# Two-layer decoder trunk on eight cores: the first MLP product of blocks 2 to 7 as seven products of halves

## The chip, the cores and the metric

The kernel runs on the 8 cores of one Trainium2 chip; every core does the same work on its own prompt and sample sequences and exchanges nothing with the others. The metric is the device time of the slowest core in microseconds, the median over the runs.

## The reference, cut to what matters

Each of two layers has a mixer and a channel MLP; the change is in the MLPs.

```python
def channel_mlp(h, w1, w2):          # w1 (1024, 4096), w2 (4096, 1024)
    a = jax.nn.relu(h @ w1)
    return (a * a) @ w2
...
    h = modulate(x, norm_g[i, 1], sh2, sc2)
    x = x + g2 * channel_mlp(h, mlp_w1[i], mlp_w2[i])
```

Per core there are 2,048 prompt tokens and 128 sample tokens. Layer 0's mixer is a windowed mean with a grouped linear map, layer 1's a gated product (gelu, layer norm, a 128 x 128 map over tokens, an output product); the modulation comes from small products with w_ada.

## The kernel before, in words

Features lie on the partitions, tokens along the free axis: `xT` (f32 residual) and `hT` (bf16 normed input) hold 8 chunks of 128 features. The tokens are cut into five groups `GR` of 384, 512, 512, 384 and 384; the last holds 256 prompt and all 128 sample tokens. The 4,096 hidden features are 8 blocks b of 512. A block needs one piece of w1 and one of w2, 1 MB each in f32, which GpSimd's queue fetches into slots of a ring (`load`, line 1958; the order is `RING`), waiting for the last reader of the slot.

The order on each engine is written out by hand; semaphores (`Signal`) tie the engines together. All five engine programs are lists of calls in the order of execution.

- `up(l, b, g, fc)` (line 493, its matmul is at line 509): 8 matmuls over the 8 chunks give 128 hidden features of the group. ScalarE's `relu` (1043) and `hid` (1049) turn the bank into relu squared in bf16. Four such calls make a block's group.
- `dn` (matmul at 529), `dn2` (542): the product with w2, 8 output chunks; VectorE's `resid` adds gate times PSUM to `xT` (1418). For the sample tokens it writes a product (1427), which `flush` adds to `xT` later (1394).
- Blocks 0 and 1 (and 6 and 7 of layer 0) are done plainly. For the others two blocks form a pair B, and the product with the pair's w2 (1,024 hidden features by 1,024 outputs) on a group is done as seven products of halves, P1 to P7 (Winograd's form of Strassen's scheme: the hidden features, the outputs and the tokens are each halved): `pr` (matmul at 588), 16 matmuls of half the group's columns a product, into banks 0 to 3, read by VectorE's `xpr` (1479). It needs sums of the hidden halves (`hidden_sums`, 1286 to 1294, on GpSimd or, where `dve_sums` says so, VectorE) and of the weight halves (`wsq`, 1466, on VectorE). The sample tokens of group 4 aren't halved; `ds` does them in 8 chains.
- `two_by_two(l)` (673) sets TensorE's order: for each (B, g) in `PAIRS[l]` the eight `up` calls are woven with the seven products of the (B, g) before it. `up` takes its banks in rotation from 4 to 7 there (`next_bank`, `rota`), as do the sample chains. VectorE follows in the order of `xpair`.
- In layer 0's paired blocks the `ada` calls (439) prepare layer 1's modulation.

## Time and profile before

| | us |
|---|---|
| median of 2 runs (1271.02 to 1271.63) | 1271.33 |
| profiled execution, span of its slowest core (core 4) | 1268.6 |
| spans of its eight cores | 1261.9 to 1268.6 |

The page describes one core of one profiled execution; the span goes from its first to its last instruction, and the runs' times are device times of whole executions, so they lie a little above it. The busy time of an engine is the union of its instructions. Weight loads (PEld) run beside matmuls (PE), and each matmul's duration includes its way through the array, so the spacing of matmuls is read from the starts in the timeline and not from their mean duration.

### The profile page before, as it was taken

To read this page: it belongs to the slowest core of one execution; us is meant where nothing else is said; L and a number is where in the kernel's file an instruction comes from. 1 tells how busy PE (TensorE), PEld (TensorE's weight loads), DVE (VectorE), ACT (ScalarE), POOL (GpSimd) and SP (SyncE) were. 2 spreads that over 40 slices of the span, in tenths; PEclk is the share of its full clock that TensorE was granted. 3 is DMA by queue.
4 is the path that set the end of the run, shared out by engine and by line. 5 is a ranking of instruction groups with operands and counts; after the bars stand their busy time and mean duration, and the time that the engine had idled before them with its cause. 6 is when DMAs were issued, how large, how long until landed. Compare 5 with 4: busy or idle time off the path is not lost.

```text
span 1268.6 us, 27673 instructions; the slowest of 8 cores (1261.9 to 1268.6 us)
## 1 busy us (share of the span) xinstructions
PE 1216.0 (96%) x9017; PEld 761.6 (60%) x9017; DVE 792.5 (62%) x1716; ACT 583.9 (46%) x1094; POOL 288.3 (23%) x254
## 2 busy tenths in 40 slices
PE   2899999999999999999999999999999999999997
PEld 0445565676786774655454445545576777677675
DVE  3487875554574463557677888675454565456687
ACT  4368543443334323365544565743344343334557
POOL 2100000122514310052333231000023242340243
PEclk9899999999999999999999999999999999999998
DMA  9999568410153258371100026414110132010016
GB/s 211 217 220 171 91 86 134 80 22 1 34 102 56 46 93 150 72 133 34 34 1 1 1 41 110 84 50 84 34 35 2 34 59 44 1 34 2 2 51 233
DMA packets 20983, 91.71 MB, mean 72 GB/s; under 512 B 2752, under 2 KB 7152, under 8 KB 12768
## 3 DMA queue, kind: packets, MB, share of 16 engines
q0 software_dynamic: 11664, 76.52, 33.0%
q1 hardware_dynamic: 8640, 13.17, 3.4%
q8 instruction: 80, 1.31, 0.4%
q14 instruction: 55, 0.45, 0.1%
q10 hardware_dynamic: 544, 0.26, 0.1%
HBM read 145.95 MB, written 11.01 MB: 124 GB/s over the span
## 4 chain that ended last, share of the span: by engine, by line
PE 83%; DVE 6%; DMA 5%; issue 3%; ACT 2%; POOL 1%; DVEq 0%; ACTq 0%; POOLq 0%
PE ps L509 35%; PE ps L588 19%; PE ps L529 12%; DMA ring<-w_pack 5%; PE ps L645 4%; PE ps L631 4%; PE ps L490 2%; PE ps L669 2%; PE ps L542 2%; DVE hT_sb L1309 1%; DVE xT_sb L1418 1%; PE ps L428 1%; PE ps L439 1%; DVE hT_sb L1328 1%; ACT hT_sb L1019 1%
## 5 line engine op out<-in xcount | busy, mean ns | idle before, releaser
L509 PE MATMUL ps<-hT_sb,ring 128*128 128x384 bf16 (+3 forms) x2112 | 422.6, 345 | 4.8 <-ACT hT_sb L1019 3.0
L1043 ACT ACTIVATE arena<-ps 128x384 bf16<-128x384 f32 (+3 forms) x324 | 170.2, 526 | 478.4 <-PE ps L509 471.3
L1479 DVE SCALAR_TENSOR_TENSOR xT_sb<-ps,modT,xT_sb 128x256 f32<-128x256 f32 (+2 forms) x672 | 247.8, 425 | 203.0 <-PE ps L588 201.6
L509 PEld LDWEIGHTS ps<-hT_sb,ring 128*128 128x128 bf16 x2112 | 202.3, 98 | 163.0 <-issue 8.0
L1418 DVE SCALAR_TENSOR_TENSOR xT_sb<-ps,modT,xT_sb 128x384 f32<-128x384 f32 (+3 forms) x296 | 182.1, 628 | 135.1 <-PE ps L529 126.9
L529 PE MATMUL ps<-arena,ring 128*128 128x384 bf16 (+3 forms) x992 | 198.1, 343 | 1.7 <-ACT arena L1043 1.1
L1049 ACT ACTIVATE arena<-arena 128x384 bf16<-128x384 bf16 (+3 forms) x324 | 181.5, 561 | 31.2 <-ACT arena L1043 3.0
L588 PE MATMUL ps<-arena,ring 128*128 128x256 bf16 (+2 forms) x1728 | 169.2, 252 | 0.7 <-DVE xT_sb L1479 0.7
L1982 POOL DMA_DIRECT2D ring<-w_pack x59 | 32.9, 561 | 576.2 <-PE ps L439 256.7
L588 PEld LDWEIGHTS ps<-arena,ring 128*128 128x128 bf16 x1728 | 146.0, 98 | 24.5 <-issue 1.6
L529 PEld LDWEIGHTS ps<-arena,ring 128*128 128x128 bf16 x992 | 95.6, 98 | 83.2 <-issue 6.1
L984 ACT ACTIVATE sq<-xT_sb 128x384 bf16<-128x384 f32 (+5 forms) x216 | 106.3, 528 | 52.6 <-DVE xT_sb L1418 31.2
L2002 POOL TENSOR_TENSOR sq<-sq 128x512 f32<-128x512 f32 (+3 forms) x77 | 89.0, 1155 | 132.4 <-ACT sq L984 126.5
L509 PE MATMUL ps<-hT_sb,arena 128*128 128x384 bf16 (+1 forms) x480 | 96.9, 347 | 0.0
L1286 POOL TENSOR_TENSOR arena<-arena 128x1024 bf16<-128x1024 bf16 (+2 forms) x19 | 33.6, 1770 | 165.4 <-ACT arena L1049 113.1
L1309 DVE TENSOR_TENSOR hT_sb<-xT_sb,rstd 128x768 bf16<-128x768 f32 (+2 forms) x48 | 44.6, 972 | 37.5 <-ACT rstd L1007 37.5
L631 PE MATMUL ps<-hT_sb,ring 128*128 128x384 bf16 (+1 forms) x320 | 64.9, 347 | 2.8 <-DVE hT_sb L1328 1.4
L509 PEld LDWEIGHTS ps<-hT_sb,arena 128*128 128x128 bf16 x480 | 46.1, 98 | 33.1
L645 PE MATMUL ps<-ring,hT_sb 128*128 128x512 bf16 x272 | 64.2, 379 | 0.0
L588 PE MATMUL ps<-arena,sq 128*128 128x192 bf16 (+2 forms) x640 | 62.7, 251 | 0.0
L669 PE MATMUL ps<-arena,ring 128*128 128x384 bf16 (+1 forms) x320 | 60.5, 347 | 0.0
L588 PEld LDWEIGHTS ps<-arena,sq 128*128 128x128 bf16 x640 | 54.3, 98 | 8.8
(130 smaller groups left out, 1077.2 us busy)
## 6 DMA issues: line engine op xcount, KB each, us to landing
ring<-w_pack POOLq DMA_DIRECT2D x59, 1024.0 KB, 10.9
xT_sb<-x_pack POOLq DMA_DIRECT2D x3, 1536.0 KB, 37.2
xT_sb<-x_pack POOLq DMA_DIRECT2D x2, 2048.0 KB, 33.6
y_pack<-xT_sb SPq DMA_DIRECT2D x8, 512.0 KB, 3.5
arena<-w_pack POOLq DMA_DIRECT2D x3, 1024.0 KB, 14.8
y_pack<-xT_sb SPq DMA_DIRECT2D x8, 384.0 KB, 2.5
ring<-w_pool POOLq DMA_DIRECT2D x1, 1024.0 KB, 31.9
y_pack<-xT_sb SPq DMA_DIRECT2D x4, 256.0 KB, 3.5
```

Source lines behind the costliest of these rows:

```text
L509: ins = pe.matmul(p[:, 0:n], pv(key, 512)[:, dc, fc * 128:(fc + 1) * 128], hT[:, dc, c0:c0 + n], start=(dc == 0), stop=(dc == 7))
L529: ins = pe.matmul(p[:, 0:w], pv(key, 1024)[:, fc, dco * 128:(dco + 1) * 128], av[:, fc, a0:a0 + w], start=(fc == 0), stop=(fc == 3))
L588: ins = pe.matmul(ps[b][:, c:c + n], W[:, fc, r * 128:(r + 1) * 128], H[:, fc, :], start=(p in OPENS and r % 2 == 0 and fc == 0), stop=(p ...
L631: ins = pe.matmul(p[:, 0:n], pv(key, 512)[:, dc, (fc % 4) * 128:(fc % 4 + 1) * 128], hT[:, dc, hb(g):hb(g) + n], start=(dc == 0), stop=(dc ...
L645: pe.matmul(p, hT[:, dc, c0:c0 + 128], pv(key, 512)[:, dc, :], start=(dc == 0), stop=False)
L669: ins = pe.matmul(p[:, 0:n], pv(key, 512)[:, cc, (dco % 4) * 128:(dco % 4 + 1) * 128], ubuf(g)[:, cc, :], start=(cc == 0), stop=(cc == 7))
L984: act.activation(out=o, in_=xT[:, dc, t0:t0 + n], func=AF.Square).then_inc(sq_d.up(tag, dc), 1)
L1043: act.activation(out=av, in_=ps[book.get(("bank", "up", l, b, g, fc), 0)][:, 0:n], func=AF.Relu).then_inc(relu_d.up(l, b, g, fc), 1)
L1049: act.activation(out=av, in_=av, func=AF.Square).then_inc(hid_d.up(l, b, g, fc), 1)
L1418: dve.scalar_tensor_tensor(out=xs, in0=p[:, 0:n], scalar=mcol(l, vG, dco), in1=xs, op0=ALU.mult, op1=ALU.add).then_inc(x_d.up(*name), 1)
L1479: dve.scalar_tensor_tensor(out=xs, in0=ps[b][:, c:c + n], scalar=mcol(l, 5, dco), in1=xs, op0=ALU.mult, op1=ALU.add).then_inc(x_d.up("pr", ...
L2002: pool.tensor_tensor(out=o, in0=fa, in1=sqf[:, 512 * si:512 * si + n], op=ALU.add).then_inc(add_d.up(tag, dc), 1)
```

## The change

The product with w1 is now done for blocks 2 to 7 of both layers as seven products too (`uq`), over halves of the 1,024 input features (c), of the block's 512 hidden features (m) and of the group's tokens (t): 8 matmuls a product, n tokens wide, n being half the group (192 or 256). Products that share terms pile up in one bank: P1, then P6, P5 and P3 on top (bank 4 or 6), and P2, P7, P4 in bank 5, P7 starting afresh. ScalarE copies P1, P1 + P6 and P7 out to f32 on the way (`keep`); VectorE adds a copy to a bank (`comb`) to give quarters 11, 22 and 21; quarter 12 is complete after P3. ScalarE then does relu and square on each quarter.

The h sums (`normed_sums`) are made by GpSimd a step ahead, the first of each layer by VectorE, and `first_sum` replaces one half of `hT` by a difference as soon as block 1 has read the group; the w1 sums (`usq`) are VectorE's, in a new buffer of six and in the piece itself. Layer 0's blocks 6 and 7 become a pair with groups in order 0 to 4, their w2 product plain but over both blocks (`dn2`). The sample chains use bank 7 alone. `hidden_sums` can be called in two parts. The ring has 6 slots instead of 7 and its order is new; the descriptor space of GpSimd's DMA queue is set to 4096. The spatial weights and masks of the mixer come in later, at another place, and some loads, `ada` calls, norm and output operations stand elsewhere in the lists. `two_by_two` and `xpair` are replaced by `both_blocks` on TensorE, ScalarE and VectorE:

```diff
@@ module level
-NRING = 7
+NRING = 6
+NUS = 6
...
@@
-    return 1 < b < (6, 8)[l]
+    return b > 1
...
@@
-PAIRS = [[(B, g) for B in range(1, 3 + l) for g in ((4, 1, 2, 0, 3) if B == 3 else (4, 0, 1, 2, 3))] for l in range(2)]
+ORDER3 = [(0, 1, 2, 3, 4), (4, 1, 2, 0, 3)]
+PAIRS = [[(B, g) for B in range(1, 4) for g in (ORDER3[l] if B == 3 else (4, 0, 1, 2, 3))] for l in range(2)]
 PRODUCTS = {"P1": (0, 0), "P2": (0, 0), "P6": (0, 1), "P5": (1, 1), "P7": (1, 1), "P3": (0, 1), "P4": (1, 0)}
...
+LIST = ("P1", "P2", "P6", "P5", "P7", "P3", "P4")
+UOPENS = ("P1", "P2", "P7")
+UCLOSES = ("P2", "P4", "P3")
+UINB = ("P2", "P7", "P4")
+QUAD = {"11": (0, 0), "12": (0, 1), "21": (1, 0), "22": (1, 1)}
...
+ADAS = {3: 4, 7: 6, 8: 8, 12: 10}
...
@@ build
+    def usum(b, i):
+
+        k = 3 * (b % 2) + {1: 0, 2: 1, 4: 2}[i]
+        return usb[:, 1024 * k:1024 * (k + 1)].rearrange("p (c f) -> p c f", f=256)
+
+    def uw(l, b, c, m):
+
+        return pv(("w1", l, b), 512)[:, 4 * c:4 * c + 4, 256 * m:256 * (m + 1)]
+
+    def ufactors(l, j, b, g, p):
+
+        if p == "P1":
+            return uw(l, b, 0, 0), hx(g, 0, 0)
+        if p == "P2":
+            return uw(l, b, 1, 0), hx(g, 1, 0)
+        if p == "P3":
+            return usum(b, 4), hx(g, 1, 1)
+        if p == "P4":
+            return uw(l, b, 1, 1), hsum(l, j, g, 4)
+        if p == "P5":
+            return usum(b, 1), hx(g, 0, 1)
+        if p == "P6":
+            return usum(b, 2), hsum(l, j, g, 2)
+        return uw(l, b, 0, 1), hsum(l, j, g, 3)
+
+    def ubank(l, j, b, p):
+
+        if p in UINB:
+            return 5
+        return 4 if b % 2 == 0 or (l, j) == (1, 14) else 6
...
@@ tensor
+        def uq(l, j, b, p):
+
+            g = PAIRS[l][j][1]
+            n, bk, key = uhalf(g), ubank(l, j, b, p), (l, b, g)
+            hs = hsp_d if j else hs_d
+            W, H = ufactors(l, j, b, g, p)
+            if p in ("P1", "P2") and held[bk] is not None:
+                was, k = held[bk]
+                pe.wait_ge(was.h, was.at(*k))
+                held[bk] = None
+            if p == "P1":
+                need_piece(("w1", l, b))
+            if p == "P6":
+                pe.wait_ge(kept_d.h, kept_d.at(*key, "P1"))
+                pe.wait_ge(us_d.h, us_d.at(l, b, 2))
+                pe.wait_ge(hs.h, hs.at(l, j, 2))
+            if p == "P7":
+                pe.wait_ge(comb_d.h, comb_d.at(*key, "11"))
+                pe.wait_ge(us_d.h, us_d.at(l, b, 3))
+                pe.wait_ge(hs.h, hs.at(l, j, 3))
+            if p == "P5":
+                pe.wait_ge(kept_d.h, kept_d.at(*key, "P6"))
+                pe.wait_ge(us_d.h, us_d.at(l, b, 1))
+                pe.wait_ge(hs_d.h, hs_d.at(l, g, "first"))
+            if p == "P4":
+                pe.wait_ge(kept_d.h, kept_d.at(*key, "P7"))
+                pe.wait_ge(hs.h, hs.at(l, j, 4))
+            if p == "P3":
+                pe.wait_ge(comb_d.h, comb_d.at(*key, "22"))
+                pe.wait_ge(us_d.h, us_d.at(l, b, 4))
+            for f in range(2):
+                for c in range(4):
+                    ins = pe.matmul(ps[bk][:, 256 * f:256 * f + n], W[:, c, f * 128:(f + 1) * 128], H[:, c, :],
+                                    start=(p in UOPENS and f == 0 and c == 0), stop=(p in UCLOSES and f == 1 and c == 3), skip_group_check=True)
+            ins.then_inc(acc.up("uq", *key, p), 1)
+            if p == "P3":
+                held[bk] = (relu_d, key + ("12",))
+            if p == "P4":
+                held[bk] = (comb_d, key + ("21",))
...
+        def aside(l, j, i):
+
+            if j and PAIRS[l][j - 1][1] == 4:
+                rota[0] = [7]
+                ds(l, PAIRS[l][j - 1][0], i)
+
+        def follow(l, j, i):
+
+            if j == 0:
+                rota[0] = [0, 1, 2, 3]
+                for d in ((0, 1) if i == 0 else (i + 1,)):
+                    dn(l, 1, 4, d)
+            elif l == 0 and j > 10:
+                rota[0] = [0, 1, 2, 3]
+                g = PAIRS[l][j - 1][1]
+                for d in ((0, 1) if i == 0 else (i + 1,)):
+                    dn2(("dn", 0, 7, g, d), x_d, 0, 3, g, d, 0, GR[g][1])
+            else:
+                pr(l, *PAIRS[l][j - 1], LIST[i])
+
+        def aside_of_first(l, j):
+
+            if l == 0 and j in ADAS:
+                rota[0] = [7, 6]
+                ada(1, ADAS[j])
+                ada(1, ADAS[j] + 1)
+
+        def both_blocks(l, j):
+
+            a = 2 * PAIRS[l][j][0]
+            b = a + 1
+            uq(l, j, a, "P1")
+            aside(l, j, 0)
+            uq(l, j, a, "P2")
+            aside(l, j, 1)
+            follow(l, j, 0)
+            uq(l, j, a, "P6")
+            aside(l, j, 2)
+            uq(l, j, a, "P7")
+            aside(l, j, 3)
+            follow(l, j, 1)
+            uq(l, j, a, "P5")
+            aside(l, j, 4)
+            uq(l, j, a, "P4")
+            aside(l, j, 5)
+            follow(l, j, 2)
+            aside_of_first(l, j)
+            if (l, j) == (1, 13):
+                stat("f4")
+            uq(l, j, a, "P3")
+            aside(l, j, 6)
+            uq(l, j, b, "P1")
+            aside(l, j, 7)
+            follow(l, j, 3)
+            if (l, j) in ((0, 13), (0, 14)):
+                stat("g%d" % (j - 13))
+            uq(l, j, b, "P2")
+            uq(l, j, b, "P6")
+            follow(l, j, 4)
+            if (l, j) == (0, 13):
+                tab()
+            uq(l, j, b, "P7")
+            uq(l, j, b, "P5")
+            follow(l, j, 5)
+            uq(l, j, b, "P4")
+            uq(l, j, b, "P3")
+            follow(l, j, 6)
+            if (l, j) == (0, 1):
+                rota[0] = [7, 4]
+                ada(1, 2)
+                ada(1, 3)
+            if (l, j) == (0, 10):
+                close_pr()
...
@@ scalar
+        def keep(l, j, b, p):
+
+            g = PAIRS[l][j][1]
...
+            act.wait_ge(acc.h, acc.at("uq", l, b, g, p))
+            if p == "P6":
+                act.wait_ge(comb_d.h, comb_d.at(l, b, g, "11"))
...
+            act.activation(out=saved(l, j, g, p), in_=uacc(l, j, b, g, p), func=AF.Copy).then_inc(kept_d.up(l, b, g, p), 1)
...
+        def ufinish(l, j, b, q):
+
+            g = PAIRS[l][j][1]
+            h = hquad(l, b, g, q)
+            act.wait_ge(comb_d.h, comb_d.at(l, b, g, q))
+            act.activation(out=h, in_=h, func=AF.Relu).then_inc(relu_d.up(l, b, g, q), 1)
+            usquare(l, j, b, q)
+
+        def both_blocks(l, j, *tags):
+
+            a = 2 * PAIRS[l][j][0]
+            b = a + 1
+
+            def squares(*dcs):
+                for tag in tags:
+                    sq(tag, *dcs)
+
+            keep(l, j, a, "P1")
+            squares(0)
+            ufinish(l, j, a, "11")
+            keep(l, j, a, "P6")
+            keep(l, j, a, "P7")
+            squares(1)
+            if (l, j) == (1, 14):
+                root("f1")
+            ufinish(l, j, a, "22")
+            squares(2)
+            if (l, j) == (1, 13):
+                root("f4")
+            ufinish(l, j, a, "21")
+            squares(3)
+            urelu(l, j, a)
+            keep(l, j, b, "P1")
+            usquare(l, j, a, "12")
+            squares(4, 5)
+            if (l, j) in ((0, 13), (0, 14)):
+                root("g%d" % (j - 13))
+            ufinish(l, j, b, "11")
+            keep(l, j, b, "P6")
+            squares(6, 7)
+            keep(l, j, b, "P7")
+            ufinish(l, j, b, "22")
+            ufinish(l, j, b, "21")
+            urelu(l, j, b)
+            usquare(l, j, b, "12")
...
@@ both engines
-        return B == 3 or (l, B, g) == (0, 2, 3)
-
-    def hidden_sums(eng, done, l, B, g):
+        return (l, B) == (1, 3) and g in (2, 0)
...
+    def normed_sums(eng, done, l, j):
...
+        eng.tensor_tensor(out=hsum(l, j, g, 2), in0=hx(g, 1, 1), in1=hx(g, 0, 1), op=ALU.subtract).then_inc(done.up(l, j, 2), 1)
...
+        eng.tensor_tensor(out=hsum(l, j, g, 3), in0=hsum(l, j, g, 2), in1=hx(g, 0, 0), op=ALU.subtract).then_inc(done.up(l, j, 3), 1)
...
+        eng.tensor_tensor(out=hsum(l, j, g, 4), in0=hx(g, 1, 0), in1=hsum(l, j, g, 2), op=ALU.subtract).then_inc(done.up(l, j, 4), 1)
...
@@ vector
+        def comb(l, j, b, q):
+
+            g = PAIRS[l][j][1]
+            p, kept = {"11": ("P2", "P1"), "22": ("P5", "P7"), "21": ("P4", "P6")}[q]
+            dve.wait_ge(acc.h, acc.at("uq", l, b, g, p))
+            dve.wait_ge(kept_d.h, kept_d.at(l, b, g, kept))
+            dve.tensor_tensor(out=hquad(l, b, g, q), in0=uacc(l, j, b, g, p), in1=saved(l, j, g, kept), op=ALU.add).then_inc(comb_d.up(l, b, g, q), 1)
+
+        def rest(l, j, i):
+
+            B, g = PAIRS[l][j - 1] if j else (0, 4)
+            two = (0, 1) if i == 0 else (i + 1,)
+            if j == 0:
+                xdn(l, 1, 4, *two)
+                if l == 0 and i in (2, 4, 6):
+                    wsq(0, 1, {2: 1, 4: 2, 6: 4}[i])
+                return
+            if l == 0 and j > 10:
+                xdn(0, 7, g, *two)
+                return
+            if g == 4 and i < 4:
+                for d in (2 * i, 2 * i + 1):
+                    resid("ds", l, 5, d, GS, l, B)
+                if i == 3:
+                    flush()
+                    if B < 3:
+                        wsq(l, B, 3)
+            xpr(l, B, g, LIST[i])
+            if g == 3 and i < 4:
+                usq(l, 2 * B + 3, i + 1)
+            if (g, B) == (3, 1) and i == 6:
+                wsq(l, 2, 1)
+                wsq(l, 2, 2)
+            if (g, B) == (4, 2) and i == 0:
+                wsq(l, 2, 4)
+            if l == 1 and (g, B) == (3, 2) and i == 6:
+                wsq(1, 3, 1)
+                wsq(1, 3, 2)
+            if l == 1 and (g, B) == (4, 3) and i in (0, 1):
+                wsq(1, 3, 4 - i)
+            if j in (4, 9) and i > 3:
+                usq(l, 2 * B + 2, *((1, 2), (3,), (4,))[i - 4])
+
+        def both_blocks(l, j):
+
+            a = 2 * PAIRS[l][j][0]
+            b = a + 1
+            if j and dve_sums(l, *PAIRS[l][j - 1]):
+                hidden_sums(dve, t_d, l, *PAIRS[l][j - 1], 1, 2, 3, 4)
...
+            comb(l, j, a, "11")
+            rest(l, j, 0)
+            rest(l, j, 1)
+            comb(l, j, a, "22")
+            comb(l, j, a, "21")
+            rest(l, j, 2)
+            if l == 0 and j in ADAS:
+                ada_all(1, ADAS[j])
+                ada_all(1, ADAS[j] + 1)
+            rest(l, j, 3)
...
+            comb(l, j, b, "11")
+            rest(l, j, 4)
...
+            if (l, j) == (1, 13):
+                y("f4", 0, 1, 2, 3)
+            comb(l, j, b, "22")
+            rest(l, j, 5)
+            if (l, j) == (1, 13):
+                y("f4", 4, 5, 6, 7)
...
+            comb(l, j, b, "21")
+            rest(l, j, 6)
...
+            if (l, j) == (0, 1):
+                ada_all(1, 2)
+                ada_all(1, 3)
...
@@ gpsimd
+        normed_sums(pool, hsp_d, 0, 1)
+        load(("ada", 1, 3))
...
+            was = PAIRS[0][j - 1]
+            if j < 11:
+                hidden_sums(pool, tp_d, 0, *was, 1, 2)
+            if j == 2:
+                load(("ada", 1, 4), ("ada", 1, 5))
+            if j == 6:
+                load(("ada", 1, 6), ("ada", 1, 7))
+            if j == 11:
+                load(("ada", 1, 10), ("ada", 1, 11))
+            if j < 11:
+                hidden_sums(pool, tp_d, 0, *was, 3, 4)
+            if j == 3:
+                load(("w1", 0, 4), ("w1", 0, 5))
+            if j == 4:
+                load(("w2", 0, 4))
+            if j == 7:
+                load(("ada", 1, 8), ("ada", 1, 9))
+            if j == 8:
+                load(("w1", 0, 6), ("w1", 0, 7))
+            if j == 9:
+                load(("w2", 0, 6))
...
+            else:
+                normed_sums(pool, hsp_d, 0, j + 1)
...
```

Left out: address helpers, the new `RING`, layer 1's load order (of the same kind as layer 0's), the last step of layer 1 written out with the same order, and the moved masks.

## Rows read from the trace of the kernel before

**Rows 1.** The page's first part: busy us, share of the span, instructions, by engine.
```profile
PE 1216.0 (96%) x9017; PEld 761.6 (60%) x9017; DVE 792.5 (62%) x1716; ACT 583.9 (46%) x1094; POOL 288.3 (23%) x254
```
**Rows 2.** Busy time by windows: window and length, then each engine, clock, DMA.
```profile
core 4: us, PE busy (x) PEld busy (x) DVE busy (x) ACT busy (x) POOL busy (x), PEclk, DMA share, GB/s
1000.00:1100.00 100.00, 100.00 (x864) 73.45 (x863) 56.70 (x148) 39.05 (x72) 33.69 (x23) 1.00 0.24 44
```
**Rows 3.** Waits of TensorE: for whom, us in total, times, longest.
```profile
PE ps L439 <- DMA ring<-w_pack: 9.8, 4, 4.1
...
PE ps L588 <- DVE xT_sb L1479: 0.7, 2, 0.4
```
**Rows 4.** TensorE's timeline, 512 and 256 columns: start, length, line, operation, count.
```profile
409.76 1.89 PE L509 MATMUL ps<-hT_sb,arena 128*128 128x512 bf16 x8
411.49 1.91 PE L588 MATMUL ps<-arena,ring 128*128 128x256 bf16 x16
413.24 1.89 PE L509 MATMUL ps<-hT_sb,arena 128*128 128x512 bf16 x8
```
**Rows 5.** TensorE's timeline, 384 and 192 columns.
```profile
457.48 1.46 PE L509 MATMUL ps<-hT_sb,ring 128*128 128x384 bf16 x8
458.78 1.48 PE L588 MATMUL ps<-arena,ring 128*128 128x192 bf16 x16
460.10 1.48 PE L588 MATMUL ps<-arena,sq 128*128 128x192 bf16 x16
```
**Rows 6.** TensorE's timeline, the wait for an ada piece; 128 columns.
```profile
498.94 0.96 PE L439 MATMUL ps<-siluT,ring 128*128 128x17 bf16 x32 [2.75 <-DMA ring<-w_pack]
...
1168.51 1.95 PE L588 MATMUL ps<-arena,ring 128*128 128x128 bf16 x32
1170.30 1.89 PE L509 MATMUL ps<-hT_sb,ring 128*128 128x512 bf16 x8
```
**Rows 7.** DMA issues of the page: count, size, median us to landing.
```profile
ring<-w_pack POOLq DMA_DIRECT2D x59, 1024.0 KB, 10.9
```
**Rows 8.** Instruction groups by shape: busy us, mean ns, idle before and its releaser.
```profile
L588 PEld LDWEIGHTS ps<-arena,ring 128*128 128x128 bf16 x1728 | 146.0, 98 | 24.5 <-issue 1.6
L1479 DVE SCALAR_TENSOR_TENSOR xT_sb<-ps,modT,xT_sb 128x256 f32<-128x256 f32 x280 | 122.1, 479 | 113.7 <-PE ps L588 113.3 <-issue 0.3
...
L1479 DVE SCALAR_TENSOR_TENSOR xT_sb<-ps,modT,xT_sb 128x192 f32<-128x192 f32 x252 | 87.9, 412 | 78.8 <-PE ps L588 78.0 <-DVE xT_sb L1479 0.5
...
L1479 DVE SCALAR_TENSOR_TENSOR xT_sb<-ps,modT,xT_sb 128x128 f32<-128x128 f32 x140 | 37.9, 343 | 10.5 <-PE ps L588 10.4
L1394 DVE TENSOR_TENSOR xT_sb<-xT_sb,arena 128x128 f32<-128x128 f32 x96 | 35.6, 382 | 0.2 <-DVE arena L1427 0.2
...
L1427 DVE TENSOR_TENSOR arena<-ps,modT 128x128 f32<-128x128 f32 x96 | 27.0, 284 | 19.3 <-PE ps L542 15.8 <-PE ps L529 1.3
...
L1636 DVE TENSOR_TENSOR arena<-ps,arena 128x384 bf16<-128x384 f32 x24 | 12.8, 545 | 0.0
...
L1466 DVE TENSOR_TENSOR ring<-ring 128x2048 bf16<-128x2048 bf16 x8 | 9.8, 1219 | 0.1
```
**Rows 9.** Timeline of TensorE and ScalarE, an up product of 384 and its reader.
```profile
231.06 1.46 PE L529 MATMUL ps<-arena,ring 128*128 128x384 bf16 x8
231.32 0.49 ACT L1043 ACTIVATE arena<-ps 128x384 bf16<-128x384 f32 x1 [1.50 <-PE ps L509]
...
231.90 0.52 ACT L1049 ACTIVATE arena<-arena 128x384 bf16<-128x384 bf16 x1
```
**Rows 10.** Instruction groups by shape: GpSimd's hidden sums.
```profile
L1286 POOL TENSOR_TENSOR arena<-arena 128x1024 bf16<-128x1024 bf16 x8 | 17.0, 2123 | 100.4 <-ACT arena L1049 100.3
...
L1286 POOL TENSOR_TENSOR arena<-arena 128x768 bf16<-128x768 bf16 x7 | 11.5, 1637 | 65.0 <-PE ps L588 52.2 <-ACT arena L1049 12.8
```
**Rows 11.** Timeline, VectorE's sample add beside GpSimd's sums.
```profile
1043.61 0.98 DVE L1394 TENSOR_TENSOR xT_sb<-xT_sb,arena 128x128 f32<-128x128 f32 x1
...
1044.59 1.15 POOL L1294 TENSOR_TENSOR arena<-arena 128x512 bf16<-128x512 bf16 x1
```

528 lines of the change are left out of this document (285 added, 243 removed).

## The prediction

> **What bounds the kernel now.** I read the busy shares first: TensorE is busy 96% of the span, VectorE 62%, ScalarE 46%, GpSimd 23% [rows 1]. A mean over the span hides stages, so next the windows: in a stretch of layer 1's paired blocks TensorE is busy 100 of 100 us, VectorE 57 [rows 2]. Then its waits: for VectorE's residual adds of the half-size products it waited 0.7 us in the whole span, for weight transfers 9.8 [rows 3]. Last its timeline, where products follow each other without a gap. So in the MLPs the time is the sum of the matmuls' spacings, and VectorE has slack. The change takes columns from TensorE and pays with work on the engines that now follow it.
>
> **Spacing of matmuls.** From start to start: 8 matmuls of 512 columns take 1.73 us and 16 of 256 take 1.75 us [rows 4], so 216 and 109.4 ns each; 8 of 384 take 1.30 us and 16 of 192 take 1.32 us [rows 5], so 162.5 and 82.5 ns; 32 of 128 take 1.79 us, 56 ns [rows 6]. Half the columns cost half the time down to 128.
>
> **What the change takes away.** Up to now the product with a w1 block takes 32 matmuls of the group's full width. As seven products it takes 7 x 8 = 56 of half the width. For 512 tokens: 32 x 0.216 = 6.91 us before, 56 x 0.1094 = 6.13 after, 0.79 saved. For 384: 5.20 before, 4.62 after, 0.58 saved. Per block with its two groups of 512 and three of 384: 3.33 us. Six blocks in each of two layers: 12 x 3.33 = **40.0 us**. The products with w2 keep their columns: layer 0's blocks 6 and 7 go from two chains of 4 matmuls to one of 8. Of the moved loads each ada, w1 and w2 piece is now issued at least two thirds of a step (12 us) before its first reader, where the median landing is 10.9 us [rows 7], and nearly all a whole step; so the 2.75 us for which TensorE stood before an ada piece [rows 6] should go: **42.8 us** in all.
>
> One rule of the skill speaks against this. The row is the 82.5 ns of a 192-column matmul, half of the 384 one [rows 5]. The Trainium skill (TensorE: Matmul & The Clock Gate, Back-to-back issue gap) has a stream of weight loads and matmuls sustain about 81 ns each at 128 columns and 131 at 512. Drawn straight between those, as an estimate from that page, 56 half-width matmuls would cost 5.0 to 5.5 us where 32 full ones cost 3.7 to 4.2, and the change would add about 79 us instead of taking 40. The trace has 56 and 216 ns for these two sizes [rows 4, 6], so I follow the trace.
>
> **What it adds to the other engines.** One step is one pair of blocks on one group; each layer has 15, numbered 0 to 14. U is one of the 14 new products, 8 matmuls: 0.66 us (384 tokens) or 0.875 (512). F is one product of the previous pair with w2: 1.32 or 1.75 us, 0.90 for the prompt half of group 4. A step is 14 U + 7 F = 18.5 to 24.5 us of TensorE.
> VectorE: seven sets of four residual adds, at 0.349, 0.436 or 0.271 us each (busy time over count, as they overlap a little) 9.8, 12.2 or 7.6 us; new, six sums of PSUM and a saved copy, each near the 0.533 us of PSUM with SBUF at 384 columns [rows 8], so 3.3 us, and 4.2 if 512 scales it. That is 13 to 17 us: it fits. Each w1 block adds four weight sums of 1,024 elements a partition, half of the 1.22 us for 2,048 [rows 8], 0.61 each.
> ScalarE: a relu of 0.49 and a square of 0.52 per piece now [rows 9]; after, three copies, three relus in place with three squares, and a relu and a square: 3 x 0.49 + 6 x 0.52 + 1.01 = 5.6 us per block at 384, 11.2 per step: it fits.
> GpSimd: seven sums of 1.64 to 2.12 us instead of four [rows 10], 11.5 to 14.8 us per step: it fits. Its two first sums for the previous pair end 3.3 to 4.3 us after it starts, long before the product that needs them, at 6 U + 2 F = 6.6 us.
> So averages hide it all. The cost is in the chains: copy P1 before P6, sum 11 before P7, copy P6 before P5, sum 22 before P3, and the order in which VectorE works.
>
> **An ordinary step.** A result can be read 0.26 us after the slot of its last matmul (slot end 231.06, ScalarE starts 231.32), and a follower starts 0.09 behind the instruction that it waits for [rows 9]. VectorE ends the last adds of a step 1.0 us after TensorE has left it (0.26 + 2 x 0.35), ScalarE the last square 1.3 us after (a relu and a square behind the last sum). Then sum 11 is ready at 2.0 + 0.55 = 2.55 us, P7 comes at 3 U + F = 3.3; sum 22 at 6.85, P3 comes at 6 U + 3 F = 7.9; in block b sum 11 is 1.1 us early and the copy of P6 just in time (both at 13.9). No stall, but only about 1.1 us of slack at each sum. Whatever puts more than that into VectorE's queue ahead of a sum stops TensorE.
>
> **Steps with the sample chains** (the previous group is 4: steps 1 and 6 of both layers, 11 of layer 1). The eight chains of 0.45 us now all use bank 7, so each waits until VectorE has read the one before. Followed from the start of step 6: chain 0 needs the last square of the previous step, ready at 1.4 instead of 0.66: **0.75**. Chain 1 stands behind P2; chain 0 is read only after sum 11, which needs P2: 0.26 + 0.55 + 0.28 + 0.1 for the signals = **1.2**. Chain 5 waits in the same way for chain 4, read after sum 21 of the product P4 just in front of it: **1.3**. Then chains 6 and 7, wsum 3 (1.22) and the adds of P5 lie ahead of block b's sum 11: P7 stands **0.75**, and its P5 **1.0**, as the copy of P6 stands behind a relu and a square of that sum. Sum 5.0 us, of which 3.2 follow from the order alone. In step 6 wsum 4 stands ahead of chain 2's read as well, 1.0 more. Five such steps: **27 us** (16 to 31; in layer 1's step 11 wsums 4 and 3 stand in the first half instead).
>
> **First steps** (0, both layers). The other product is dn(l, 1, 4): 14 x 0.66 + 8 x 0.65 = 14.4 us of TensorE. VectorE has per sample chain a residual add of 0.44, a product of 0.28 and an add of 0.37 [rows 8], 8.7 in all, the sums 3.3, three wsums 3.7 (layer 0) and, ahead of it, first_sum and three h sums of about 0.5 each, P6 waiting for the first of them: 17.7 us. I take **3.5 each, 7 together** (4 to 9).
>
> **Steps at which w1's sums are made** (4 and 5, 9 and 10). In step 4, sums 1 to 4 of the next block stand in the second half, between residual adds and sum 22 or 21; in step 5 four more stand in the first half, one before each of the chain's points. These sums read two SBUF tensors, and such an instruction stands while GpSimd runs: the 128x128 f32 add takes 0.98 us instead of 0.28 and ends at 1044.59, where GpSimd's sum ends and its next begins [rows 11, 8]. GpSimd runs more than half of each step, with 1.64 to 2.12 us an instruction. At 0.61 each and no hold the four need 0.4 us more than the 1.1 of slack at two points: 1.5 us a pair of steps. With a hold of half a GpSimd sum (0.8) each: 0.9 in step 4, 0.75 for ScalarE's late copy of P1, 1.6 at sum 22 and 1.1 at sum 11 of step 5, 1.0 behind it: 5.3. I take **4.3 each, 17 in all** (6 to 21), near the upper end, as GpSimd's sums run just then.
>
> **The last two steps of layer 1.** VectorE has the h-sums of the previous pair ahead of sum 11 (4 x about 0.55), and 4.5 to 5.4 us of output scaling between the sums. Added up as above, 7.5; part of it stood behind the last product before. I take **6** (3 to 8).
>
> In blocks 0 and 1, first_sum and four weight sums per block of w1 lie beside up and down products with seven banks: 0, since at most 1.7 us of them stand ahead of a read and seven banks of 0.65 us cover 4.5; 2 us if that cover is gone. The ada pairs in banks 7 and 6 or 4, the masks moved behind step 11 and the squares of g0 and g1 moved up in layer 0's lighter last steps: 0 to 2, I take 0.
>
> **Sum.** Stalls 27 + 7 + 17 + 6 = 57 us, less 42.8 = +14.2. From the profiled execution's span of 1268.6 us that gives 1282.8; the runs lie 2.7 above it at 1271.3, so **1286 us**, +1.1%.
>
> **Rivals.**
> (a) VectorE catches up nearly everywhere: only the order of the sample chains stays, 5 x 3.2 = 16 us. Then 1271.3 - 42.8 + 16 = **1245 us**. For it: VectorE has 2 to 5 us free in a step by the sums above, and TensorE's wait for it is 0.7 us now [rows 3]. Against: slack at a sum is about 1.1 us, and the free time lies between products.
> (b) VectorE becomes the bound in the crowded steps, through GpSimd's hold: GpSimd does 7 sums a step instead of 4, VectorE 8 w1 sums per pair of blocks; if 40 of the 48 weight sums stand a whole 1.64 instead of 0.8 and the 40 sample adds 0.7 longer each, that is 0.8 x 40 + 0.7 x 40 = 60 us, of which I let a third, 20, fall where there is no slack: **1306 us**. Place: steps 1, 4 to 6 and 9 to 11. It decides once VectorE ends a step over 2.5 us late, as then ScalarE and GpSimd start the next one late too. For it: the row of 0.98 us. Against: GpSimd is idle for parts of each step, and a late TensorE gives VectorE time.
> (c) The spacing does not follow the columns once the products are cut: with 98 ns, the weight load's own duration [rows 8], for each half-width matmul, the gain is 12 x (2 x 1.42 - 3 x 0.29) = 24 us instead of 40: **1302 us** with my stalls. Against: the 82.5 ns of matmuls of just this form. The page of the Trainium skill cited above (TensorE: Matmul & The Clock Gate, Back-to-back issue gap) would have it worse, over 1350 us by the estimate there.
>
> **Chances.** Forecast 0.56, (a) 0.20, (b) 0.20, (c) 0.04. The forecast's own range, with the bounds of the four stalls (29 to 69, net -14 to +26), is 1258 to 1298. The range to hold it 8 times in 10 reaches into (a) and (b): 1248 to 1303. A difference of 2% (25 us) is about what a measurement of this kernel can tell from none: faster, under 1246, only most of (a) with a bit more luck, 0.18; slower, over 1297, (b) and (c) less a little, 0.21; within, 0.61.
>
> **What would show it.** Right: TensorE's matmuls of w1 at 82 and 109 ns, their busy time down by some 40 us; TensorE idle up by 40 to 60 us, mostly released by VectorE's sums and its reads of bank 7, bunched in steps 0, 1, 4 to 6, 9 to 11 and almost none in 2, 3, 7, 8; the sample steps some 5 us over their TensorE sum of 19.1 (14 x 0.66 + 7 x 0.90 + 8 x 0.45); the 2.75 us before ada gone; VectorE's busy share over 70%. Wrong: even stalls in all steps (the chains through ScalarE were mis-sized), sample chains without a wait of 1.2 us, or w1's sums standing under 0.7 us each beside GpSimd.

## The result and the profile after

The changed kernel takes 1305.4 us (two runs, 1305.2 to 1305.6) against 1271.3: ratio 1.027, 95% interval 1.026 to 1.029. It is 34 us slower; 1286 was forecast, with a range of 1248 to 1303. The profiled execution has a span of 1303.5 us.

Busy us, share of the span and instructions of each engine, from the page of after:
```profile
PE 1192.6 (91%) x10405; PEld 875.5 (67%) x10457; DVE 909.6 (70%) x1892; ACT 664.7 (51%) x1274; POOL 468.1 (36%) x350
```
Against [rows 1], TensorE is busy 23.4 us less in a span 34.9 us longer, so it stands 58.3 us more. VectorE rose from 62% to 70% and GpSimd from 23% to 36%.

What TensorE waits for, in after (line of the waiting matmul, releaser, us in total, times, longest):
```profile
PE ps L629 <- DVE arena L1671: 17.6, 12, 2.7
PE ps L712 <- DVE arena L1760: 13.3, 18, 1.7
PE ps L712 <- ACT arena L1224: 8.8, 13, 0.9
PE ps L526 <- DMA ring<-w_pack: 6.1, 2, 5.1
...
PE ps L712 <- DVE arena L1531: 2.6, 2, 2.5
...
PE ps L675 <- DVE xT_sb L1723: 0.5, 3, 0.2
```
L629 are the sample chains, which wait until VectorE (L1671) has read the one before in the same bank. L712 are the new products with w1; they wait for the quadrant sums (L1760), for ScalarE's copy (L1224) and for an h sum (L1531, nearly all of it in layer 1's step 0). No wait of TensorE in after ends with a GpSimd instruction. L526 are the ada products: their 6.1 us of waits lie in the first 100 us of the kernel, and the 2.75 us in the paired blocks [rows 6] is gone. The adds of the w2 products, 0.7 us in [rows 3], still cost only 0.5.

TensorE's timeline in an ordinary step and in a first one (start, length, line, shapes, count):
```profile
232.26 1.48 PE L712 MATMUL ps<-hT_sb,ring 128*128 128x192 bf16 x16 [0.33 <-DVE xT_sb L1662]
233.58 1.46 PE L616 MATMUL ps<-arena,ring 128*128 128x384 bf16 x8
...
281.87 1.04 PE L712 MATMUL ps<-arena,usum 128*128 128x256 bf16 x8
282.74 1.04 PE L712 MATMUL ps<-arena,ring 128*128 128x256 bf16 x8
```
Sixteen matmuls of 192 columns take 1.32 us from their start to the next (232.26 to 233.58), 82.5 ns each, and eight of 256 take 0.87 (281.87 to 282.74), 109 ns: the spacings of [rows 4, 5]. So the columns saved are time saved, and the loss is in waits.

Windows of after, one a step (start and end, length, then each engine's busy us and count, TensorE's granted clock, DMA share, GB/s):
```profile
core 6: us, PE busy (x) PEld busy (x) DVE busy (x) ACT busy (x) POOL busy (x), PEclk, DMA share, GB/s
369.45:398.47 29.02, 21.89 (x291) 20.23 (x289) 21.81 (x55) 10.29 (x22) 12.62 (x9) 0.94 0.45 75
...
398.47:421.81 23.34, 23.25 (x291) 21.74 (x289) 14.13 (x38) 13.02 (x23) 14.61 (x10) 1.00 0.45 73
922.02:943.50 21.48, 17.77 (x147) 14.07 (x145) 14.94 (x37) 8.74 (x20) 4.28 (x3) 0.84 0.28 50
...
249.82:278.80 28.98, 23.83 (x354) 22.09 (x352) 18.98 (x59) 12.60 (x26) 12.63 (x9) 0.94 0.22 39
564.79:590.50 25.71, 20.45 (x177) 15.34 (x177) 17.47 (x37) 12.49 (x26) 3.41 (x4) 1.00 0.29 50
```
The second row is layer 0's step 7: TensorE is busy nearly all the time. The first is step 6, with the sample chains: 7 of 29 us idle. The others are layer 1's step 0 and layer 0's steps 1 and 14. Taking from each step's length the sum of its matmuls' spacings leaves what it lost:

| steps | forecast, us | after, us |
|---|---|---|
| sample chains: layer 0 steps 1, 6; layer 1 steps 1, 6, 11 | 27 | 8.3, 9.9; 6.4, 8.5, 6.8 = 39.8 |
| first steps | 7 | 3.1, 7.0 = 10.2 |
| w1 sums: 4, 5, 9, 10 of both layers | 17 | 11.8 |
| layer 1 steps 13, 14 | 6 | 7.1 |
| layer 0 step 14 | 0 | 5.9 |
| the other steps | 0 | 1.1 |
| sum | 57 | 75.9 |

75.9 less the forecast gain of 42.8 is 33.1; the spans differ by 34.9. Of the 18.9 us of stalls missed, the sample steps take 12.8.

The table is that of core 6, the slowest. The eight cores run the same program, and their ordinary steps agree to 0.1 us, but these differ: layer 0's step 1 takes 27.3 us on four cores and 28.4 to 29.0 on four, its step 6 29.0 to 31.9, layer 1's step 0 19.6 to 21.5, step 6 26.9 or 27.6, step 11 27.8 or 28.9, and the stretch from layer 0's step 14 to layer 1's step 0 357.2 or 358.9. In the mean of the cores the sample steps lose 38.1 us instead of 39.8. So a difference of 1 to 2 us in one of these steps of one core says little by itself.

What one of these steps looks like: VectorE, GpSimd and TensorE at the start of layer 0's step 6 in after (369.45 is the step's first matmul):
```profile
370.38 1.22 DVE L1710 TENSOR_TENSOR sq<-ring 128x2048 bf16<-128x2048 bf16 x1
370.74 1.87 POOL L1499 TENSOR_TENSOR arena<-arena 128x512 bf16<-128x512 bf16 x1 [1.32 <-ACT arena L1237]
371.70 1.99 DVE L1710 TENSOR_TENSOR sq<-sq,ring 128x2048 bf16<-128x2048 bf16 x1
373.61 0.55 DVE L1760 TENSOR_TENSOR arena<-ps,arena 128x384 bf16<-128x384 f32 x1
374.08 0.28 DVE L1671 TENSOR_TENSOR arena<-ps,modT 128x128 f32<-128x128 f32 x1
374.50 1.01 PE L629 MATMUL ps<-arena,ring 128*128 128x128 bf16 x8 [2.72 <-DVE arena L1671]
375.31 1.91 PE L675 MATMUL ps<-arena,ring 128*128 128x128 bf16 x16
375.76 1.17 POOL L1507 TENSOR_TENSOR arena<-arena 128x512 bf16<-128x512 bf16 x1
375.90 2.30 DVE L1638 TENSOR_TENSOR xT_sb<-xT_sb,arena 128x128 f32<-128x128 f32 x1
...
377.01 0.97 PE L712 MATMUL ps<-arena,usum 128*128 128x192 bf16 x8
```
The two w2 weight sums of step 5's end (L1710) stand ahead of sum 11 (L1760). The second takes 1.99 us instead of 1.22; GpSimd's sum, itself 1.87 instead of 1.17, runs from 370.74 to 372.61. So sum 11 comes at 373.61, chain 0 is read at 374.08, and chain 1 stands 2.72 us. Behind it, 16 matmuls of 128 columns take 1.70 us (375.31 to 377.01) instead of 0.90: TensorE's clock is granted at its half level (0.50 over this stretch), 1.2 GHz instead of 2.4. And a sample add that takes 0.28 us alone (L1638) takes 2.30 beside GpSimd's sums of 375.76 and 376.87.

### The profile page after: what moved, and what is told of

The parts are those of the page before. It is cut to its first block, busy times and chain, and to the rows that moved or that the text cites. A ratio compares the mean times of both kernels' runs of the same rounds, so it can differ in the third digit from the quotient of the medians.

```text
span 1303.5 us, 32397 instructions; the slowest of 8 cores (1297.0 to 1303.5 us)
## 1 busy us (share of the span) xinstructions
PE 1192.6 (91%) x10405; PEld 875.5 (67%) x10457; DVE 909.6 (70%) x1892; ACT 664.7 (51%) x1274; POOL 468.1 (36%) x350
## 3 DMA queue, kind: packets, MB, share of 16 engines
q0 software_dynamic: 11664, 76.52, 33.1%
## 4 chain that ended last, share of the span: by engine, by line
PE 71%; DVE 10%; issue 8%; DMA 5%; ACT 4%; DVEq 0%; POOL 0%; ACTq 0%; POOLq 0%
PE ps L712 20%; PE ps L675 16%; PE ps L596 7%; PE ps L616 7%; PE ps L629 6%; DMA ring<-w_pack 5%; PE ps L772 4%; PE ps L758 4%; PE ps L796 2%; DVE xT_sb L1662 2%; DVE arena L1760 2%; DVE xT_sb L1723 1%; DVE hT_sb L1553 1%; PE ps L526 1%; DVE hT_sb L1572 1%
## 5 line engine op out<-in xcount | busy, mean ns | idle before, releaser
L1244 ACT ACTIVATE arena<-arena 128x384 bf16<-128x384 bf16 (+1 forms) x180 | 101.4, 563 | 263.8 <-DVE arena L1760 263.7
L2319 POOL DMA_DIRECT2D ring<-w_pack x62 | 34.9, 564 | 394.1 <-PE ps L526 150.1
L1237 ACT ACTIVATE arena<-arena 128x384 bf16<-128x384 bf16 (+1 forms) x240 | 135.6, 565 | 19.7 <-ACT arena L1244 0.4
L1760 DVE TENSOR_TENSOR arena<-ps,arena 128x384 bf16<-128x384 f32 (+1 forms) x172 | 103.9, 608 | 53.4 <-PE ps L712 38.4
L596 PE MATMUL ps<-hT_sb,ring 128*128 128x384 bf16 (+3 forms) x659 | 128.1, 338 | 6.0 <-DMA ring<-w_pack 1.9
L712 PE MATMUL ps<-hT_sb,usum 128*128 128x192 bf16 (+1 forms) x960 | 109.6, 257 | 15.8 <-ACT arena L1224 8.3
L629 PE MATMUL ps<-arena,ring 128*128 128x128 bf16 (+3 forms) x728 | 98.1, 279 | 23.2 <-DVE arena L1671 17.6
L712 PE MATMUL ps<-arena,ring 128*128 128x192 bf16 (+1 forms) x960 | 110.0, 258 | 6.0 <-DVE arena L1760 6.0
L1224 ACT ACTIVATE arena<-ps 128x384 f32<-128x384 f32 (+1 forms) x172 | 88.9, 526 | 50.5 <-PE ps L712 49.0
L1531 POOL TENSOR_TENSOR arena<-hT_sb 128x768 bf16<-128x768 bf16 (+1 forms) x28 | 51.7, 1846 | 175.0 <-PE ps L712 175.0
L712 PE MATMUL ps<-hT_sb,ring 128*128 128x192 bf16 (+1 forms) x960 | 104.9, 257 | 1.9 <-DVE arena L1760 0.8
L596 PEld LDWEIGHTS ps<-hT_sb,ring 128*128 128x128 bf16 x672 | 63.7, 98 | 59.2 <-issue 7.7
L712 PEld LDWEIGHTS ps<-hT_sb,usum 128*128 128x128 bf16 x960 | 84.6, 98 | 28.2 <-issue 22.3
L1198 ACT ACTIVATE arena<-ps 128x384 bf16<-128x384 f32 (+3 forms) x84 | 42.5, 509 | 107.0 <-PE ps L596 100.9
## 6 DMA issues: line engine op xcount, KB each, us to landing
ring<-w_pack POOLq DMA_DIRECT2D x62, 1024.0 KB, 10.9
ring<-w_pool POOLq DMA_DIRECT2D x1, 1024.0 KB, 33.1
```

The source lines that it names most:

```text
L596: ins = pe.matmul(p[:, 0:n], pv(key, 512)[:, dc, fc * 128:(fc + 1) * 128], hT[:, dc, c0:c0 + n], start=(dc == 0), stop=(dc == 7))
L629: ins = pe.matmul(p[:, 0:w], pv(key, 1024)[:, fc, dco * 128:(dco + 1) * 128], hidden(l, 2 * B + k, g)[:, fc, a0:a0 + w], start=(k == 0 and ...
L712: ins = pe.matmul(ps[bk][:, 256 * f:256 * f + n], W[:, c, f * 128:(f + 1) * 128], H[:, c, :], start=(p in UOPENS and f == 0 and c == 0), s ...
L1224: act.activation(out=saved(l, j, g, p), in_=uacc(l, j, b, g, p), func=AF.Copy).then_inc(kept_d.up(l, b, g, p), 1)
L1237: act.activation(out=h, in_=h, func=AF.Square).then_inc(hid_d.up(l, b, g, q), 1)
L1244: act.activation(out=h, in_=h, func=AF.Relu).then_inc(relu_d.up(l, b, g, q), 1)
```

## The experiments

The kernel before ran at 1271.2 to 1271.9 us in each group, so times stand beside each other. Where an expectation says "after", it is the changed kernel.

**E1. Two banks for the sample chains.**
```diff
-                rota[0] = [7]
+                rota[0] = [7, 6]
                 ds(l, PAIRS[l][j - 1][0], i)
...
-        return 4 if b % 2 == 0 or (l, j) == (1, 14) else 6
+        return 4 if b % 2 == 0 or (l, j) == (1, 14) or sampled(l, j) else 6
```
Block b's P1 then follows chain 7 and P5 of the w2 products in these steps.


> The changed kernel, with banks 7 and 6 in turn for the sample chains and, in the five steps that have them, both blocks' P1, P6, P5, P3 in bank 4 (block b's P1 then comes behind the fourth w2 product). Theory: of the 75.8 us by which the paired steps now exceed their sum of matmul spacings, 39.8 lie in these five steps, because a chain waits until VectorE has read the one before, and that read stands behind a sum; with a second bank the waits ahead of chains 1 and 5 (1.1 to 2.7 us each) go and with them the stretches at the low clock behind the long ones: 12 to 20 us less, about 1288. Rival: VectorE is simply full in these steps (21.8 us of work against 19.1 us of TensorE in step 6), so the waits only move to the sums 11 and 22: under 5 us less.


1294.8 us, ratio to before 1.016 (1.009 to 1.024): 10.6 less than after. A second bank is worth a third of the loss, a little less than I expected. In the mean of the cores layer 0's step 6 is 3.4 us shorter, layer 1's steps 1, 6 and 11 are 2.5, 2.8 and 1.7; layer 0's step 1 is 2.2 us shorter on some cores and longer on the slowest, which stood there for a reason of its own (last section).

**E2. The chains read in the order in which they end.** Only VectorE's order changes:
```diff
+            chain(l, j, 0)
             comb(l, j, a, "11")
...
+            chain(l, j, 4)
             comb(l, j, a, "22")
...
-                for d in (2 * i, 2 * i + 1):
-                    resid("ds", l, 5, d, GS, l, B)
+                chain(l, j, *((1,), (2, 3), (5,), (6, 7))[i])
```


> The changed kernel with one difference in VectorE's order: it reads sample chain 0 ahead of sum 11, chain 4 ahead of sum 22, and the others so that no chain stands behind a sum or a set of adds that needs a later product. Nothing is added or left out. Theory (order): 8 to 15 us less than the changed kernel, as chains 1 and 5 lose their waits; in steps 6 and 11, where two weight sums stand ahead, only about 0.6 of the 2.7. Rival (VectorE is full): under 4 us less, and the idle time of TensorE moves from the chains' line to that of the new products.


1297.1 us, 1.018 (1.009 to 1.027): 8.3 less, the low end of what I expected. In the mean of the cores layer 0's steps 1 and 6 are 3.0 and 1.1 us shorter, layer 1's steps 1, 6 and 11 2.4, 1.3 and 1.6.

**E3 and E4. No sample chains**, in after and in before. In both, the w2 products of the sample columns in blocks 2 to 7 are left out, with their reads and adds.
```diff
-                ds(l, PAIRS[l][j - 1][0], i)
...
-                for d in (2 * i, 2 * i + 1):
-                    resid("ds", l, 5, d, GS, l, B)
```


> The changed kernel without the sample tokens' product with w2 in the paired blocks that use the sample chains (all eight chains of five steps and their adds are left out). The matmuls left out are 5 x 3.6 = 18 us. Theory: the chains cost about 35 us more than their matmuls, so about 1305 - 18 - 30 = 1257, 1250 to 1264. Rival (the excess in these steps is VectorE's weight sums, whatever the chains do): 1280 and more.

> The kernel before with the same chains left out. It had no waits there, so it should lose only their matmuls, 18 us: about 1253. If the chains are what makes the change slow, the run without chains of the changed kernel lies within 6 us of this one; if not, it lies still 15 or more above it.


1265.4 us (0.994, 0.991 to 0.997) and 1253.5 (0.984, 0.975 to 0.992). Before gives back 17.9 us, after 40.0. So the chains bring 22 us of the 34, less than expected: without a single chain the change still loses 11.9, which lies between the 6 and the 15 that I had named. By the reckoning of the table, the five sample steps without chains still lose some 17 us of their 39.8. VectorE, GpSimd and TensorE in layer 0's step 6 there:
```profile
361.55 1.21 DVE L1708 TENSOR_TENSOR sq<-ring 128x2048 bf16<-128x2048 bf16 x1
362.87 1.99 DVE L1708 TENSOR_TENSOR sq<-sq,ring 128x2048 bf16<-128x2048 bf16 x1
366.28 4.02 DVE L1708 TENSOR_TENSOR rstd<-ring,sq 128x2048 bf16<-128x2048 bf16 x1
...
366.93 1.18 POOL L1505 TENSOR_TENSOR arena<-arena 128x512 bf16<-128x512 bf16 x1
368.05 1.16 POOL L1509 TENSOR_TENSOR arena<-arena 128x512 bf16<-128x512 bf16 x1
...
372.05 1.44 PE L712 MATMUL ps<-hT_sb,usum 128*128 128x192 bf16 x8 [2.38 <-DVE arena L1758]
```
One kind of sum takes 1.21, 1.99 and 4.02 us. The last starts ahead of GpSimd's two sums and ends at 370.30, 1.1 us after they are over (369.21): nearly its own 1.21 us behind them.

**E5. The waits filled**, with matmuls that nothing reads. They take TensorE's time themselves, up to 2.5 us a place (44 of 56 ns):
```diff
             uq(l, j, a, "P2")
+            fill(l, j, 16 if j == 1 else 44 if j else 0)
             aside(l, j, 1)
...
+                for _ in range(k):
+                    pe.matmul(ps[6][:, 0:128], ones, ones, start=True, stop=True)
```


> The changed kernel with matmuls of 128 columns that nothing reads put into TensorE's longest waits: 16 or 44 of them into a free PSUM bank ahead of the second sample chain of each sample step (layer 0 steps 1 and 6, layer 1 steps 1, 6 and 11) and 44 ahead of P6 in step 0 of layer 1. Nothing is left out. Theory A (part of the loss is TensorE's clock, which the rows of after show at half its level for 1.7 to 3.4 us of work behind each wait of 2.5 us and more): the granted clock of these steps goes from 0.94 and 0.84 back to 1.00, the matmuls behind the waits take 0.90 instead of 1.70 us a group of 16, and the kernel is 6 to 10 us faster than after: 1296 to 1300 us. Theory B (the clock costs nothing, since VectorE and not TensorE sets when such a step ends): the clock is 1.00 and the time stays at 1303 to 1307.


1304.3 us (1.026, 1.025 to 1.028), 1.1 less than after: the time that theory B gave. The granted clock did go up in these steps:
```profile
core 2: us, PE busy (x) PEld busy (x) DVE busy (x) ACT busy (x) POOL busy (x), PEclk, DMA share, GB/s
369.02:399.51 30.49, 24.60 (x334) 22.91 (x333) 22.33 (x55) 10.28 (x22) 12.64 (x9) 0.94 0.43 71
...
250.99:278.28 27.29, 23.22 (x370) 21.49 (x368) 19.18 (x59) 12.62 (x26) 12.63 (x9) 1.00 0.26 41
```
Where it is 1.00, the steps are 0.1 to 2.0 us shorter than on the slowest core of after (28.98 to 27.29 in the last row), but step 6 of layer 0 is 1.5 longer. Together that is 4.2 us less; 4.1 us came back on this core before step 0 of layer 0, behind its step 14 and at the end, where the edit changes nothing. So the 1.1 us of the whole are not what the clock costs, and theory B's reason does not hold. The price stands in after itself. In layer 1's step 11 TensorE stands 2.58 us before chain 1 on core 6 and on core 0; behind that wait core 6 was granted half the clock for a while and core 0 was not (core 6 first):
```profile
1174.86:1203.78 28.92, 24.34 (x291) 21.83 (x290) 21.47 (x55) 12.45 (x22) 12.23 (x8) 0.94 0.01 2
...
1172.01:1199.82 27.81, 23.01 (x290) 20.55 (x289) 20.77 (x55) 12.45 (x22) 12.29 (x8) 1.00 0.01 2
```
That is 1.1 us. In the same way the lower clock costs 1.1 to 1.7 us in layer 0's step 1, 0.5 and 1.9 in layer 1's step 0 (clock 0.92 and 0.84), 0.7 in its step 6, and nothing in layer 0's step 6 (29.2 us at 1.00 and at 0.94): some 5 us on the slowest core, about half of the 10 that I had read from the slow matmuls.

**E6. The w2 sums apart**, so that none stands ahead of a sample step:
```diff
-            if (g, B) == (3, 1) and i == 6:
-                wsq(l, 2, 1)
-                wsq(l, 2, 2)
-            if (g, B) == (4, 2) and i == 0:
+            if (g, B) == (3, 1) and i in (4, 5):
+                wsq(l, 2, i - 3)
+            if (g, B) == (4, 2) and i == 4:
                 wsq(l, 2, 4)
```
and the same for pair 3 of layer 1.


> The changed kernel with only the places of the w2 weight sums on VectorE changed: the sums 1 and 2 of the next pair of blocks stand behind the reads of P7 and P3 instead of both at the end of the step, so that no weight sum precedes the first reads of the sample step after it, and sum 4 stands behind the sample chains instead of ahead of them. Theory A (the 2.7 us waits at the second chain of layer 0 step 6 and layer 1 steps 6 and 11 come from the two weight sums at the end of the step before): those three waits go below 1.2 us, the clock stays at 1.00 there, the three steps are 3 to 4.5 us shorter each, and the kernel is 8 to 13 us faster than after: 1292 to 1297 us. Theory B (VectorE has the same work to do and is merely late elsewhere): the waits reappear in steps 5 and 10 or later in the sample steps, and the time is 1302 to 1306.


1304.1 us (1.027, 1.025 to 1.028), 1.3 less, which is less than its own runs differ (1303.1 to 1306.6): theory B. On the slowest core layer 0's step 6 is 1.3 shorter, layer 1's 1.8 longer. GpSimd, VectorE and TensorE where layer 1's step 6 begins (1056.57):
```profile
1054.90 1.64 POOL L1538 TENSOR_TENSOR arena<-hT_sb,arena 128x768 bf16<-128x768 bf16 x1 [0.64 <-PE ps L712]
1054.93 2.69 DVE L1710 TENSOR_TENSOR sq<-sq,ring 128x2048 bf16<-128x2048 bf16 x1
...
1057.55 0.54 DVE L1760 TENSOR_TENSOR arena<-ps,arena 128x384 bf16<-128x384 f32 x1
...
1060.46 0.59 PE L629 MATMUL ps<-arena,ring 128*128 128x128 bf16 x4 [2.84 <-ACT arena L1237]
```
The sum was moved beside GpSimd's last h sum, which starts 0.03 us ahead of it, and takes 2.69 us. Now the quadrant sum behind it, ScalarE's squares and chain 0 are late. But this is the slowest core alone. The same two instructions on core 0:
```profile
1055.79 2.74 POOL L1538 TENSOR_TENSOR arena<-hT_sb,arena 128x768 bf16<-128x768 bf16 x1 [0.64 <-PE ps L712]
1055.82 1.21 DVE L1710 TENSOR_TENSOR sq<-sq,ring 128x2048 bf16<-128x2048 bf16 x1
```
Here VectorE is not held and GpSimd is, 2.74 us instead of 1.64, and the step takes 25.56 us, as on six more cores: 1.3 to 2.0 less than in after. Layer 0's step 6 is 1.6 shorter in the mean of the cores, but layer 1's step 11 is 0.8 longer. So each of the two steps 6 is shorter on seven cores, and the slowest core is the one that lost what the others won. Which of two instructions that start 0.03 us apart is held differs from core to core.

**E7. The edges**: block 3's w1 sums spread over step 0, the bias table in bank 7 during steps 12 and 13, the banks behind step 14 in the order in which they were written.
```diff
-            if (l, j) == (0, 13):
+            if (l, j) == (0, 12):
+                rota[0] = [7]
                 tab()
...
+                if i in (1, 2, 3):
+                    usq(l, 3, *((1,), (2,), (3, 4))[i - 1])
```


> The changed kernel with the first steps and the last step of layer 0 mended: block 3's w1 sums on VectorE spread over step 0 instead of ahead of it, the bias table's TensorE product in bank 7 in step 12 and its eight VectorE operations in step 13, and the banks behind step 14 taken in the order in which they were last written. Theory A (order alone costs in these places): layer 0 step 0 loses 1 to 2 us, layer 1 step 0 loses 4 to 6 (the 2.46 us wait and the half clock behind it), step 14 loses 4 to 5; together 9 to 12: 1293 to 1296 us. Theory B (the sums delay step 0's own halves instead): the gain is only that of step 14, 4 to 5 us: 1300 to 1302.


1303.7 us (1.026, 1.025 to 1.027), 1.7 less. Layer 1's step 0 takes 17.2 us on all cores: it lost the 4.3 us that theory A gave it (3.4 in the mean of the cores). Layer 0's steps 0, 12 and 13, to which sums and table went, are 0.2 to 0.6 longer each. Step 14 gave nearly nothing: its two waits for VectorE are gone, but the first w2 product on group 4 now comes before ScalarE has made block 7's last square:
```profile
588.99 0.81 PE L629 MATMUL ps<-arena,ring 128*128 128x384 bf16 x4 [2.18 <-ACT arena L1240]
```
Behind that wait 16 matmuls of 384 columns take 4.28 us instead of 2.60, at the lower clock. From the start of step 14 to the first matmul of L772, in the mixer, it takes 45.9 us against 46.7. Neither theory had that.

**E8. All orders at once** (E1, E2, E6, E7).


> All mends of order at once, nothing left out: two banks for the sample chains, their reads in order of completion, w2 sums apart, the edges. If the losses are stalls of order that lie in different places, the four single gains add up, less the overlap in the sample steps: 1305 less 20 to 24 for the sample steps, less 9 to 12 for the edges, 1270 to 1277 us, about the time of the kernel before. If VectorE's amount of work is what binds in the steps with weight sums, the sum falls short and the time is 1282 to 1290.


1290.4 us (1.016, 1.014 to 1.017), 15.0 less, where the single gains add to 21.9 (by the mean of the cores 14.8 and 16.4). Orders recover under half of the loss; the time lies just above the range of the second theory.

**E9, E10 and E13. Less work on GpSimd, on VectorE, on both.** Three quarters of the width of GpSimd's sums in steps 3 to 14 (E9), of VectorE's weight sums of the second and third pair (E10), or of both (E13) are left out; instructions and waits stay:
```diff
-            eng.tensor_tensor(out=tsum(g, 2), in0=B22, in1=B12, op=ALU.subtract)
+            eng.tensor_tensor(out=q4(done, j, tsum(g, 2)), in0=q4(done, j, B22), in1=q4(done, j, B12), op=ALU.subtract)
...
-                dve.tensor_tensor(out=usum(b, 1), in0=uw(l, b, 0, 1), in1=uw(l, b, 1, 1), op=ALU.add)
+                dve.tensor_tensor(out=usum(b, 1)[:, 0:few(l, b // 2)], in0=uw(l, b, 0, 1)[:, 0:few(l, b // 2)], ...)
```


> The changed kernel with GpSimd's sums (of the hidden values and of the normed input) over a quarter of their columns in the steps 3 to 14 of both layers; three quarters of these sums are left out, the instructions and waits stay. Theory A (GpSimd's sums hold VectorE's two-input operations, 1.99 and 2.30 us instead of 1.22 and 0.28, and so make VectorE late in the sample steps and at the halves): layer 0 step 6 and layer 1 steps 6 and 11 lose 3 to 5 us each, the w1-sum steps lose their 1 to 2 us, 10 to 18 us in all: 1287 to 1295. Theory B (the chain of one bank and the order of reading bind, whatever GpSimd does): under 4 us, 1301 to 1305.

> The changed kernel with VectorE's weight sums (w1 and w2) of the second and third pair of blocks of both layers over a quarter of their rows; three quarters of these sums are left out, the instructions and waits stay. It takes some 30 us of VectorE's 910 away, nearly all in steps 4 to 6 and 9 to 11. Theory A (VectorE's amount of work in these steps binds): steps 4, 5, 9 and 10 lose their 11.8 us of stalls, steps 6 and 11 lose 3 us each, 15 to 20 us in all: 1285 to 1290. Theory B (the waits are latencies from one engine to the next, and the sums only fill what would be idle): under 5 us, 1300 to 1305.

> The changed kernel with both cuts at once: GpSimd's sums of steps 3 to 14 and VectorE's weight sums of the second and third pairs over a quarter of their width, three quarters of each left out. If the two causes (the hold by GpSimd and the amount of VectorE's sums) are separate terms, their gains of 10.9 and 13.6 us add to 24.5: 1281. If they are one cause, a weight sum being long because GpSimd holds it, the second cut finds most of the gain gone: 1288 to 1291.


1294.5 us (1.018, 1.017 to 1.020), 1291.8 (1.016, 1.014 to 1.018) and 1286.5 (1.012, 1.011 to 1.014): 10.9, 13.6 and 18.9 less than after. E9 is in the range of its theory A, E10 just outside, and E13 lies between its two figures. In E9 VectorE's instructions are the same as in after, and the sum of 371.70 is now
```profile
369.92 1.26 DVE L1714 TENSOR_TENSOR sq<-sq,ring 128x2048 bf16<-128x2048 bf16 x1
```
In steps 4 to 14 of after no other engine waits for a GpSimd instruction or for a load, so what E9 gains comes through the hold. GpSimd's hold on VectorE is a cause by itself, and so is the amount of VectorE's sums; 5.6 us of the 24.5 are counted in both. Most of that is in steps 4, 5, 9 and 10, which are 0.8 to 1.1 us shorter each in E9 and in E10 and 1.0 to 1.6 in E13: a weight sum there is long because it is held. In the mean of the cores these steps give back 7.7, 7.2 and 10.2 us, the sample steps 4.7, 6.8 and 11.0; in E13 the sample steps lose 27.1 us instead of 38.1.

**E11. Whole products in steps 0, 1, 5, 6 and 10**, a version meant to beat both:
```diff
+            if plain(l, j):
+                rota[0] = [4, 5, 6, 7] if j else list(range(8))
+                for kind, i in weave(8, 7 + nds if j else 8):
+                    if kind == 0:
+                        up(l, a + i // 4, g, i % 4)
...
+                    elif i < nds:
+                        ds(l, PAIRS[l][j - 1][0], i)
+                    else:
+                        pr(l, *PAIRS[l][j - 1], LIST[i - nds])
```


> A version meant to beat both: in steps 0, 1, 5, 6 and 10 of both layers the product with w1 is made whole, as in the kernel before (64 matmuls of the full width, banks 4 to 7 in turn, all eight sample chains with them), and only the other 20 steps have the seven products of halves; the w1 sums go into the plain steps, where VectorE has no quadrants to add. Nothing is left out. Theory A (the stalls belong to steps in which halves meet sample chains, first steps or w1 sums): the ten steps lose their 51 us of stalls, steps 4 and 9 their 3.9, and the product costs 1.2 to 1.3 us more in each of the ten: 1305 less 55 plus 12.5, 1263 us, 1260 to 1270. Theory B (VectorE's amount of work carries over into whichever steps come next): the halved steps behind the plain ones wait instead, and the time is 1272 to 1285.


1294.6 us (1.019, 1.017 to 1.020): 10.8 less than after, not 42, and outside the ranges of both theories. Step 5 costs what it should (349.43 to 369.07, 19.6 us), but at the start of step 6:
```profile
373.51 4.82 DVE L1777 TENSOR_TENSOR hT_sb<-hT_sb 128x768 bf16<-128x768 bf16 x1
373.57 1.17 POOL L1550 TENSOR_TENSOR arena<-arena 128x512 bf16<-128x512 bf16 x1
374.68 1.16 POOL L1554 TENSOR_TENSOR arena<-arena 128x512 bf16<-128x512 bf16 x1
375.79 2.12 POOL L1579 TENSOR_TENSOR arena<-hT_sb 128x1024 bf16<-128x1024 bf16 x1
...
378.67 1.12 PE L610 MATMUL ps<-hT_sb,ring 128*128 128x384 bf16 x3 [5.50 <-DVE arena L1719]
```
An h sum that takes 0.55 us alone (L1729 at 227.38 in after) takes 4.82 while GpSimd runs three sums one behind the other, and the chains' reads queue behind it.

**E12. The same with VectorE's sums moved** off the boundaries where GpSimd's sums begin, and E1 and E2 in layer 1's step 11:
```diff
-                if (l, j) in ((0, 5), (1, 6)):
-                    first_sum(l, PAIRS[l][j][1])
...
+            if j == 8:
+                first_sum(l, (4, 0)[l])
...
+                    if j in (5, 10) and i < 4:
+                        usq(l, a + (i > 1), *((1, 2), (4,))[i % 2])
```


> The version with whole products in steps 0, 1, 5, 6 and 10, with VectorE's other work put where GpSimd's sums and the sample chains do not meet it: the w1 sums of the second and third pair in the first half of steps 5 and 10, the in-place sum of the odd block in the step after, the late first h sum (4.82 us under GpSimd's hold in the run before) in step 8, the w2 sums apart, the gains of layer 1's vectors at the end of step 2, and two banks with early reads for the one sample step that still has halves. Nothing is left out. Theory A (what kept the version before from its 1263 us is VectorE's lateness at the starts of layer 0 steps 2 and 6 and layer 1 step 11: waits of 3.0, 5.5 and 6.9 us and the half clock behind them): those waits go below 1.5 us, and the time is 1272 to 1280. Theory B (VectorE's work is only moved again and is held wherever it lies): 1286 to 1294.


1282.1 us (1.009, 1.007 to 1.010): 23.3 less than after, 12.5 less than E11, and still 10.9 above before: between the two theories (1272 to 1280, 1286 to 1294). Its waits of TensorE:
```profile
PE ps L693 <- DVE xT_sb L1780: 6.6, 4, 3.1
...
PE ps L614 <- DVE arena L1728: 5.7, 4, 2.6
PE ps L730 <- DVE arena L1818: 3.9, 4, 1.7
```
The waits for quadrant sums fell from 13.3 to 3.9 us and those for the chains' reads from 17.6 to 5.7 (L614, whole products with w1, which share banks with the chains); new are 6.6 for the adds of the w2 products, which come behind the chains' reads. No version with the whole computation beats the kernel before.

## Why the prediction was wrong

- **Gain of 42.8 us: held.** The spacings are 82.5 and 109 ns, and ordinary steps lose 1.1 us together. Rival (c) is out.
- **Sample-chain steps, 27: mis-sized, 39.8 measured.** This is the failed step, and 12.8 of the 18.9 us missed on stalls. The mechanism by the order held where nothing else came in: in layer 1's step 1 chain 1 waits 1.08 us (1.2 forecast) and chain 5 1.08 (1.3), P7 0.45 and P5 0.79 (0.75, 1.0). What I left out: in "followed from the start of step 6" VectorE was free 1.0 us after the step began, but two w2 sums stand at the end of step 5, and so in layer 1's steps 5 and 10. And GpSimd's hold, which I priced for w1's sums only, takes the second of each such pair (1.99 for 1.22, 3 of the 20 w2 sums; up to 4.02 in E3) and a sample add behind it (2.30 for 0.28). Over all 88 sample adds the mean is 0.378 us, as before the change (0.382 in [rows 8]), so only the place of that hold is new. E3 and E4 give 22 us to the chains; with hold and amount both cut, in E13, these steps lose 27.1 us, about the forecast. A further 3.5 us on the slowest core is the lower clock in three of the five steps (E5).
- **w1-sum steps, 17: too high, 11.8.** I took 0.8 us of hold for each sum. The groups of after by shape (busy us, mean ns):
```profile
L1741 DVE TENSOR_TENSOR usum<-ring 128x1024 bf16<-128x1024 bf16 x12 | 18.5, 1542 | 0.0
...
L1752 DVE TENSOR_TENSOR usum<-ring,usum 128x1024 bf16<-128x1024 bf16 x12 | 8.2, 683 | 0.0
L1748 DVE TENSOR_TENSOR ring<-ring 128x1024 bf16<-128x1024 bf16 x12 | 8.2, 681 | 0.0
```
  Only the first of the four is held: 8 of the 12 take 1.85 to 2.08 us, the 4 made outside these steps 0.69. The others have their 0.68, or 0.83 at most.
- **First steps, 7: 10.2**, over the bound of 9. In layer 1's step 0 four w1 sums stand between the last adds and the h sums, and P6 waits 2.46 us. E7 moved them and won 4.3 there. Of the 7.0 us there 1.9 is the lower clock.
- **Layer 0's step 14, priced at nothing: 5.9.** The bias table's eight operations stand ahead of a bank's read (1.6 us), and two z operations, 2.34 us together, ahead of another (2.66). With both waits mended in E7 a wait for ScalarE took their place, so only 0.8 us of it was won.
- **Last two steps, 6: 7.1.** Held, within 3 to 8.
- **Clock, priced at nothing.** Steps at 0.94 and 0.84 were not foreseen. The cores of after that kept 1.00 in the same steps show them worth some 5 us on the slowest core, and part of the 39.8 and 10.2 above is this.
- **The signs named.** Held: the two spacings, 58 us more idle (40 to 60), its place in the steps named but for layer 0's step 14, the ada wait gone. Missed: TensorE's busy time fell by 23, not 40, in part since it also counts matmuls at half clock; VectorE is at 70%, not over it; the sample steps lose 8 us, not 5; most w1 sums stand at 0.68, which I had named as a sign against.
- **Rivals.** (b), VectorE bound through GpSimd's hold, 1306, came closest, but its figure is luck. It had 40 of the 48 w1 sums held by 1.64 us and 40 sample adds by 0.7; 8 w1 sums were, by 1.3 us each, and the adds no more than before. Cutting GpSimd's sums (E9) gives 11 us. (a) is out: it had only the order of the chains cost time, and all orders mended (E8) give under half of the loss.

On the hold the Trainium skill (SBUF — State Buffer, Who interferes with whom) says that a VectorE instruction with two SBUF inputs contends with a GpSimd one that reads SBUF, over a port pair that is an exclusive lock. The traces agree (1.99 us for 1.22 beside GpSimd's sum, 1.26 with that sum cut in E9), and show one VectorE sum standing beside three GpSimd sums in a row: 4.82 us in E11.

## What to carry over

Price work that goes to a slack engine at each point where something waits behind it, not by its share: here 2 to 5 us free in a step did not help the sums that stood ahead of a read that had 1.1 us. When VectorE and GpSimd both sum SBUF tensors, count every two-input instruction of VectorE, the old ones too, and look where GpSimd's begin. Read a change of 1 or 2 us on all cores before you believe it: E6 looks like a wait that moved on the slowest core, and is a gain on seven. Where a faster product shortens each step, the fixed chains of a step (chains in one bank, four or five instructions of another engine) need the same time in less cover.

## What the runs showed of the hardware

A held VectorE sum can stand through several GpSimd instructions: 0.55 us became 4.82 (E11), 1.21 became 4.02 (E3). GpSimd is held in the same way: 1.64 us became 2.74 (E6, core 0). With starts 0.03 us apart, VectorE was held on one core (2.69 us) and GpSimd on another.

In E1 and E8 TensorE stopped once in the middle of a w2 product of layer 0's step 1, with no engine to wait for. Cores 4 and 1 of E1 (core 4 first):
```profile
260.78 0.61 PE L679 MATMUL ps<-arena,ring 128*128 128x128 bf16 x8 [3.62 <-issue]
...
257.85 0.61 PE L679 MATMUL ps<-arena,ring 128*128 128x128 bf16 x8 [0.88 <-issue]
```
In E1 it is 3.6 us on core 4, 2.3 on core 5, 1.4 on core 6, 0.9 on core 1, 0.3 on core 3 and none on cores 0, 2 and 7; in E8 3.4 on core 6. A 1 MB weight load was on its way (issued at 251.14 in E8), and from 250 to 265 the instruction queue q8 moved 2 packets; but cores without the stop had such a load and such packets too (core 4 of E8: load at 251.89, 2 packets). The cause stays open.

Behind the same wait of 2.58 us the granted clock fell to half on three cores of after and stayed full on five; the fall cost 1.1 us (27.81 to 28.92). In layer 0's step 6, where VectorE was late anyway, it cost nothing (29.2 us with and without).
